# A gated MLP's entry on one Trainium2 core: last three tiles on ScalarE and VectorE, no zeroing of the sums, a later first down split

**Profile.** How to read it: one execution, slowest core, us unless ns; L and a number is a source line. 1 busy time by engine, 2 the same in 40 slices (tenths; PEclk the granted TensorE clock), 3 DMA queues, 4 the chain that set the end, 5 groups by cost and what they waited for, 6 DMA issues and landing times. The chain is left out here.

```text
span 1958.2 us, 25863 instructions
## 1 busy us (share of the span) xinstructions
PE 1803.3 (92%) x9865; PEld 1681.1 (86%) x9865; DVE 874.4 (45%) x1145; ACT 407.0 (21%) x633; POOL 625.8 (32%) x306
## 2 busy tenths in 40 slices
PE   5599988888888899999999879999999999999996
PEld 2499988778778799999978879999999999999994
DVE  1610233576566500122243465455454554554556
ACT  4332311222222301200044211101101101101103
POOL 1323332111111133233245353333432432432424
PEclk7699998899999899999989989999999999999998
DMA  9145331211111011121042210201101101101204
GB/s 370 37 157 204 135 105 54 78 42 28 39 39 33 22 49 43 52 62 48 16 140 94 89 60 27 65 20 44 55 20 54 54 21 54 54 21 54 86 21 155
DMA packets 141393, 137.05 MB, mean 70 GB/s; under 512 B 4515, under 2 KB 126610, under 8 KB 138258
## 3 DMA queue, kind: packets, MB, share of 16 engines
q1 hardware_dynamic: 138306, 124.40, 19.7%
q10 hardware_dynamic: 3024, 11.80, 1.5%
HBM read 116.99 MB, written 19.19 MB: 70 GB/s over the span
## 5 line engine op out<-in xcount | busy, mean ns | idle before, releaser
L171 PE MATMUL p_up<-h,wup_halves 128*128 128x384 f32 x3024 | 528.7, 335 | 10.3 <-DVEq L1683 10.0
L171 PEld LDWEIGHTS p_up<-h,wup_halves 128*128 128x128 f32 x3024 | 526.7, 188 | 11.7 <-issue 10.3
L155 POOL TENSOR_TENSOR ws_halves<-ws_raw,ones 128x1024 fp32r<-128x1024 f32 (+1 forms) x60 | 101.1, 1686 | 670.9 <-PE p_ring L171 265.7
L1809 PE MATMUL p_down<-w_down_halves,mlp_hidden 128*128 128x512 f32 x1188 | 275.9, 393 | 6.3 <-DVE mlp_hidden L1687 3.4
L1809 PEld LDWEIGHTS p_down<-w_down_halves,mlp_hidden 128*128 128x128 f32 x1188 | 223.5, 189 | 56.2 <-DVE middle L1693 6.9
L171 PE MATMUL p_mix<-h,ws_halves 128*128 128x384 f32 x1152 | 207.1, 339 | 10.6 <-SPq L123 6.8
L171 PEld LDWEIGHTS p_mix<-h,ws_halves 128*128 128x128 f32 x1152 | 204.6, 192 | 11.7 <-issue 11.7
L171 PE MATMUL p_ring<-h,ws_halves 128*128 128x384 f32 x864 | 189.3, 366 | 8.0 <-SPq L123 5.2
L1693 DVE TENSOR_TENSOR middle<-middle,p_down 128x512 f32<-128x512 f32 x198 | 135.5, 687 | 121.4 <-PE p_down L1809 118.2
L171 PEld LDWEIGHTS p_proj<-h,ws_halves 128*128 128x128 f32 x864 | 154.2, 193 | 22.8 <-ACT h L461 14.4
L155 POOL TENSOR_TENSOR wup_halves<-wup_raw,ones 128x1024 fp32r<-128x1024 f32 x42 | 80.6, 1920 | 290.1 <-PE p_up L171 278.8
(11 more groups left out here) (221 smaller groups left out, 1901.8 us busy)
## 6 DMA issues: line engine op xcount, KB each, us to landing
wup_raw<-w_up SPq DMA_DIRECT2D x42, 512.0 KB, 3.8
w_ada_slice<-w_ada SPq DMA_DIRECT2D x16, 1024.0 KB, 6.5
ws_raw<-w_in SPq DMA_DIRECT2D x28, 512.0 KB, 5.6
w_down_raw<-w_down SPq DMA_DIRECT2D x11, 1024.0 KB, 5.9
w_ada_first<-w_ada SPq DMA_DIRECT2D x8, 1024.0 KB, 10.5
ws_raw<-w_bgate SPq DMA_DIRECT2D x16, 512.0 KB, 4.1
k_logf_v_scratch<-middle ACTq DMA_DIRECT2D x12, 576.0 KB, 2.8
x_after_mixer_scratch<-x_tile_mid SPq DMA_DIRECT2D x9, 512.0 KB, 2.6
```

Source lines behind the costliest of these rows:

```text
L155: pool.tensor_tensor(hi, raw, ones[:, 0:1].unsqueeze(1).to_broadcast([P, k, P]), ALU.mult) \
L171: last = pe.matmul(out[:, 0:G], self.halves[:, s, a, kt * P:(kt + 1) * P], moving[:, b, kt, g * G:(g + 1) * G], start=(j == 0 and kt == 0) ...
L1809: last = pe.matmul(pdn[:, half, :], ff[:, a, f, t * P:(t + 1) * P], wd[:, b, f, half * HALF:(half + 1) * HALF], start=(j == 0 and f == 0), ...
```

**Starting point.**

| what | before |
|---|---|
| time, median of 3 runs | 1960.13 us (1955.56 to 1961.93) |
| the profiled execution | 1959.94 us, span 1958.2 us |
| TensorE busy | 1803.3 us, 92% |
| VectorE busy | 874.4 us, 45% |
| GpSimd busy | 625.8 us, 32% |
| ScalarE busy | 407.0 us, 21% |
| chain that ended last: up products (L171) | 26% of the span |
| chain that ended last: down products (L1809) | 13% of the span |

**Reference program.**

```python
def causal_dwconv(u, buf, w):
    L = u.shape[1]
    full = jnp.concatenate([buf.astype(u.dtype), u], axis=1)
    y = full[:, 0:L] * w[0]
    for k in range(1, CONV_W):
        y = y + full[:, k:k + L] * w[k]
    return y, full[:, -(CONV_W - 1):]
...
def conv_ffn(h, buf, w_up, conv_w, w_down):
    gate, val = jnp.split(h @ w_up, 2, axis=-1)
    gate, new_buf = causal_dwconv(gate, buf, conv_w)
    return (jax.nn.silu(gate) * val) @ w_down, new_buf
...
        x = x + gt1 * rmsnorm(m, g_post_mix[l])
        h = rmsnorm(x, g_pre_ffn[l]) * (1.0 + sc2) + sh2
        ff, fb = conv_ffn(h, fb_in[l], w_up[l], ffn_conv_w[l], w_down[l])
        x = x + gt2 * rmsnorm(ff, g_post_ffn[l])
```

**Patch.**

- Tiles 6, 7 and 8 are modulated by `last_modulate`, tile 7 into the buffer `xn[1]` and the others into `full`. Their high halves are copied by ScalarE and their low halves made by VectorE (`low_half`), one tile at a time; GpSimd does tiles 0 to 5.
- ScalarE is told to load the table of silu ahead of the first hidden tile.
- `out_sum` is no longer zeroed; the first turn's 18 down pieces are copied into it (`first_down`) instead of added. For that the second turn is taken out of VectorE's loop.
- On GpSimd, the first split of down weights waits until the first convolution has read its rows; the first turn is taken out of the loop.

```diff
--- before.py
+++ after.py
@@ -1379,7 +1379,9 @@
                 return pT[:, 1 - s]
-            last_tile = full[:, 0, :].rearrange("p (k t) -> p k t", t=P)
+            def last_full(t):
+
+                return (xn[1] if t == NPT - 1 else full[:, 0, :]).rearrange("p (k t) -> p k t", t=P)
             room = Q[:, :, :].rearrange("p h t -> p (h t)")
             gate = [room[:, n * D:(n + 1) * D] for n in range(2)]
@@ -1516,7 +1518,7 @@
                             z_lo(i * 2 + s + 4, s)
                             halves_of_h(pool, "mid", i, s, full)
                     z_lo(NPT, 0)
-                    for t in range(4, NPT):
+                    for t in range(4, NPT - 2):
                         halves_of_h(pool, "mid", t // 2, t % 2, full)
                     def up_tiles(u, f):
@@ -1532,7 +1534,11 @@
                         pool.wait_ge(sem("wd_hi"), g + 1)
                         pool.tensor_tensor(lo, wd_raw[:, :, :], f32(hi), ALU.subtract).then_inc(sem("wd_lo"), 1)
-                    with pool.Fori(0, TURNS - 1, 1) as g:
+                    up_tiles(0, 1)
+                    pool.wait_ge(sem("conv_read"), 2)
+                    down_tile(0)
+                    up_tiles(0, 2)
+                    with pool.Fori(1, TURNS - 1, 1) as g:
                         up_tiles(g * 2, 1)
                         down_tile(g)
                         up_tiles(g * 2, 2)
@@ -1586,8 +1592,10 @@
                     norms(NPT // 2 - 1, 1, None)
                     norms(NPT // 2, 0, None)
-                    act.wait_ge(sem("mid_h"), NT)
-                    act.activation(h[:, 0, :, NP_:], last_tile, ACT.Copy).then_inc(sem("mid_hi"), 1)
+                    for t in range(NPT - 2, NT):
+                        act.wait_ge(sem("mid_h"), t + 1)
+                        act.activation(h[:, 0, :, t * P:(t + 1) * P], last_full(t), ACT.Copy).then_inc(sem("mid_hi"), 1)
+                    act.preload_act_table_set("silu_and_others")
                     def hidden(g, f):
@@ -1650,12 +1658,35 @@
                             modulate(dve, "mid", i, s, t_slot(s), full, scale2, shift2)
                             residual(i + 1, s, False)
                     residual(NPT // 2, 0, True)
-                    for s in range(2):
-                        modulate(dve, "mid", NPT // 2 - 1, s, t_slot(s), full, scale2, shift2)
-                    modulate(dve, "mid", NPT // 2, 0, t_slot(0), full, scale2, shift2, sample=True)
-                    dve.wait_ge(sem("mid_h"), NT)
-                    dve.wait_ge(sem("mid_hi"), NT)
-                    dve.tensor_tensor(h[:, 1, :, NP_:], last_tile, f32(h[:, 0, :, NP_:]), ALU.subtract).then_inc(sem("mid_lo"), 1)
+                    def low_half(t):
+                        tok = slice(t * P, (t + 1) * P)
+                        dve.wait_ge(sem("mid_h"), t + 1)
+                        dve.wait_ge(sem("mid_hi"), t + 1)
+                        dve.tensor_tensor(h[:, 1, :, tok], last_full(t), f32(h[:, 0, :, tok]), ALU.subtract) \
+                            .then_inc(sem("mid_lo"), 1)
+
+                    def last_modulate(t, split):
+
+                        sample = t == NPT
+                        out, src = last_full(t), t_slot(t % 2).rearrange("p a (k t) -> p (a k) t", t=P)
+                        if sample:
+                            view = lambda ap: ap.rearrange("p k (b l) -> p k b l", l=LS)
+                            sc, sh = (m[:, :, 1:C].unsqueeze(3).to_broadcast([P, KD, NB, LS]) for m in (scale2, shift2))
+                        else:
+                            view = lambda ap: ap
+                            sc, sh = (m[:, :, 0:1].to_broadcast([P, KD, P]) for m in (scale2, shift2))
+                        dve.wait_ge(sem("mid_xT"), t + 3)
+                        dve.wait_ge(sem("mid_lo"), SLOTS + split)
+                        dve.tensor_tensor(view(out), view(src), sc, ALU.mult).then_inc(sem("mid_pT"), 1)
+                        dve.wait_ge(sem("mid_pT"), t + 3)
+                        dve.tensor_tensor(view(out), view(out), sh, ALU.add).then_inc(sem("mid_h"), 1)
+
+                    last_modulate(NPT - 2, NPT - 2)
+                    last_modulate(NPT - 1, NPT - 2)
+                    low_half(NPT - 2)
+                    last_modulate(NPT, NPT - 1)
+                    low_half(NPT - 1)
+                    low_half(NPT)
                     STEPS = 7
@@ -1696,15 +1727,23 @@
                         for n in range(DOWNS):
                             add_part(g, n)
-                    dve.memset(out_sum[:, :, :, :], 0.0).then_inc(sem("sum_zero"), 1)
+                    def first_down():
+                        for n in range(DOWNS):
+                            dve.wait_ge(sem("down_mm"), n + 2)
+                            dve.tensor_copy(out_sum[:, n // 2, n % 2, :], pdn[:, n % 2, :]).then_inc(sem("down_free"), 1)
+
                     dve.memset(U[:, 0:2], 0.0).then_inc(sem("u_zero"), 1)
                     dve.wait_ge(sem("u_zero"), 1)
-                    dve.wait_ge(sem("sum_zero"), 1)
                     hidden(0, 0)
                     low(0, 0)
                     hidden(0, 1)
                     low(0, 1)
-                    with dve.Fori(1, TURNS, 1) as g:
+                    hidden(1, 0)
+                    first_down()
+                    low(1, 0)
+                    hidden(1, 1)
+                    low(1, 1)
+                    with dve.Fori(2, TURNS, 1) as g:
                         hidden(g, 0)
                         add_down(g - 1)
                         low(g, 0)
```

**Forecast.** TensorE was taken to bound the stretch. Gains of 4.9 + 1.5 + 10.0 + 2.5 = 18.9 us, less 0.5 us for a longer gap, led to a forecast of 1941.5 us, between 1937.5 and 1947.

**Effect.** The edit saved 1.0% of the run time.

| what | before | after |
|---|---|---|
| time, median of 4 runs each | 1960.52 us (1955.56 to 1961.93) | 1937.90 us (1937.38 to 1940.27) |
| ratio after / before, 95% interval | | 0.9895 (0.9876 to 0.9914) |
| the profiled execution | 1959.94 us, span 1958.2 us | 1937.49 us, span 1935.8 us |
| first up product (L1781, L1820) starts | 1094.37 us | 1090.38 us |
| first down product (chain: L1809, L1848) | 1190.13 us | 1167.46 us |

The entry became 18.68 us shorter, and the first up product already came 3.99 us earlier; from the first down product to the end of the span, both kernels take about the same (768.1 and 768.3 us). The spans differ by 22.4 us.

A forecast was written before the change was run, and what follows sets the result against it.

The forecast's parts named there:

- the first hole of TensorE: At the entry, TensorE's wait for the low half of tile 8: 4.9 us, forecast to be given back whole.
- the slow matmuls behind it: Behind the first hole, 48 matmuls took 10.15 us against 8.60 before it: 1.5 us of clock to gain.
- the second hole: At the entry, TensorE's wait for the first convolution and product on VectorE: 10.0 us, forecast to be given back whole.
- its slow matmuls: TensorE's matmuls at slow clock behind the second hole: about 2.5 us to gain.
- a longer wait at the first up split: A longer gap where TensorE meets the first up split at full speed: 0.5 us taken off the gain.
- the last tiles would be ready before TensorE asked: Low half of tile 8 done near 1109.2 us; TensorE's group ahead runs until 1112.2, so it never waits.
- the convolution would be over in time beside the two up splits alone: Convolution over by about 1128 us, product near 1131, before TensorE asks for the bank at about 1133.5.
- The weight given to the zeroing: On VectorE, the convolution ending the second hole was said to have stood behind 7.7 us of zeroing.
- The clock: TensorE's granted clock before the change: 0.61 right behind the second hole, 1.00 soon after; about 2.5 us to gain.
- The prediction's way to end on the other side: GpSimd, delayed by convolution and down split, delivers up halves late, and code stalls at fetching: over 25 us together, about 1968 us.

**Why the prediction was right.**

Forecast was 1941.5 us, 18.6 us below the 1960.13 us that it started from (its sum gave 18.4 us). The median was 1937.9 us, and 1940.1 us when the changed kernel was run again (ratios 0.9895 and 0.9910, whose 95% intervals, 0.9876 to 0.9914 and 0.9891 to 0.9928, both hold the forecast's 1941.5 / 1960.13 = 0.9905). The main cause is the place of the first down split on GpSimd: moved alone in the kernel before, it shortened the entry of the MLP, from the first up product to the first down product, from 95.76 to 83.78 us and the kernel to 0.9930 (0.9913 to 0.9946) of its time. The rest is the path of the last three tiles, which alone gave 7.25 us of entry, ratio 0.9941 (0.9925 to 0.9958).

- The sum was 4.9 + 1.5 for the first hole of TensorE (before the last tile is ready) and the slow matmuls behind it, 10.0 + 2.5 for the second hole (while VectorE does the first convolution) and its slow matmuls, less 0.5 for a longer wait at the first up split: 18.4 us. From the traces before and after, the entry gave: the first hole 4.94; matmuls around it 1.85 (two groups of 48 took 8.60 and 10.15 us, and together now 16.90); the second hole 9.99; matmuls around it 2.30 (12.78 + 39.74 against 50.22 us for the same 288); the wait for the first up split 0.40 more (0.76 against 0.36). That is 18.68 us, the whole difference of the entries (95.76 and 77.08 us).
- That the last tiles would be ready before TensorE asked was right: forecast 3.0 us early, they were 3.1 us early (the last low half ended 14.6 us after the first up product started, and half of the 96 matmuls behind were done at 17.7 us). A tile had waited for GpSimd's two copies of the one before (1.90 and 2.43 us) and the handovers; with ScalarE and VectorE and a second buffer, tile 8 waits for nothing.
- That the convolution would be over in time beside the two up splits alone was right: forecast 11.7 us after TensorE's gate group ended, measured 12.1 us after ScalarE began to drain it, and the value bank was free at 1127.18 us, 2.6 us before TensorE wanted it (at 1129.8: 1117.24 us and 72 of the 288 matmuls that took 50.22 us).
- The weight given to the zeroing was wrong in its reason. The prediction listed the 7.7 us of zeroing, which stood ahead of the convolution, as part of what made the second hole. In the kernel before the gate rows were drained at 1125.76 us and the zeroing ended at 1126.58 us, so only 0.8 us of it lay behind the drain. Left out alone it changed nothing (1.0004, 0.9993 to 1.0015), and put back into the changed kernel it changed nothing either (entry 76.77 against 77.08 us, ratio to before 0.9888 against 0.9895 and 0.9910). It was worth 3.3 us of entry in one setting, with the new tile path and the early split (88.51 to 85.25 us). The sum didn't suffer, as it priced the hole and not the zeroing.
- The cause of the second hole was contention. While GpSimd splits a tile, a convolution step on VectorE that has started behind it ends only after the split does. With the down split put back early in the changed kernel, two steps of 128 elements took 8.23 us beside the down splits of 3.60 and 4.56 us, where they take 0.74 us in the changed kernel while GpSimd waits; the entry went from 77.08 to 85.25 us. The Trainium skill, page "SBUF — State Buffer", section "SBUF: two separate sides", says that a GpSimd operation and a VectorE operation with two inputs in SBUF, or in a two-port mode, contend for one shared pair of ports: the one that starts first has it for the whole instruction, and the other blocks. By that rule each step that is left waits out one split, and the trace agrees; it agrees also in that the product with the value rows, which has one input in PSUM, took 1.35 us both beside a down split in the changed kernel and without one before.
- The clock was as forecast: before, 0.61 of full speed was granted in the 5 us window behind the second hole (1151 to 1156 us) and 1.00 after it; in the changed kernel 1.00 in the same window, where TensorE had not stopped. Behind the first hole it was 0.65 (1117.12 to 1122 us). The Trainium skill, page "TensorE: Matmul & The Clock Gate", Part 1, has the chip gate the clock by how busy the array has recently been; the dips behind the idle times, and their absence without, agree.
- The prediction's way to end on the other side, up halves late from GpSimd and a stall at fetching, did not show. In the changed kernel TensorE's waits from the entry to 1945 us were 0.8 us for the up split, and 3.4 and 3.0 us for VectorE in the down products, and these last two are the same before.
- The 4 us more in the first comparison are not the change's. The first up product started at 1094.4 us before, and at 1090.4 and 1094.3 us in two profiles of the changed kernel, and it lay between 1090.4 and 1096.7 us in all eight profiles taken; the entry was 77.08 us in both of the changed kernel. So the first median, 1937.9 us, came near the lower end of the forecast range (1937.5 us) by chance of the run; by the entry alone the gain is 18.7 us.

What remains open: the early load of silu's table was not tried by itself. It ended 7.5 us before ScalarE's next operation in the changed kernel (1104.95 and 1112.43 us), where a load before stood ahead of the first drain for 1.28 us. Two kernels without the zeroing and with the early split differ in the tile path and this load; the second hole is 9.30 us in the one with the old tiles and 6.43 us in the one with the new, where the convolution starts 1.28 us earlier against GpSimd's splits. This points to the load, and no run shows it alone. Behind the entry the load shows no gain: before, ScalarE loaded a table 22 times in the MLP (1.28 us each, twice in a turn), and in the changed kernel once, ahead of it, and yet the stretch from the first down product to the end took 768.1 and 768.3 us. The copies in place of additions were only tried together with leaving the zeroing out.

**What to carry to other kernels.**

When a VectorE chain gates TensorE, look at what GpSimd runs beside it: a long GpSimd operation with slack of its own belongs behind the chain. Here that took a wait on one semaphore, and done alone it was worth 12 us of entry, where leaving out 7.7 us of VectorE work ahead of the chain was worth none. Price a hole by what ends it, and then test each contributor alone: a chain whose steps are paced by another engine ends with that engine, and with the zeroing left out alone, the convolution started 3.5 us earlier against GpSimd's splits and ended 0.7 us earlier, as its end still waited for the same split. Add the slow matmuls behind a hole to its price, here 2.3 us on 10.0 and 1.9 us on 4.9.

**What the runs showed of the hardware that was not expected.**

- VectorE's slowdown beside GpSimd is by whole operations and hits short ones hardest: in the changed kernel the reads of 16 and 3 parameters a partition took 0.18 and 0.16 us beside an idle GpSimd, and with the tile part alone, where they met its up splits, 2.14 and 1.92 us.
- It goes both ways: GpSimd's first low up split took 2.43 us with the tile part alone, and 2.75 us in the changed kernel, where the convolution's long steps ran beside it; the second took 2.43 and 3.29 us.
- VectorE stood 1.87 us between its last low half and the zeroing with nothing to wait for that the profile shows, in every kernel that has the zeroing (before, and three variants); without it the next operation followed at once. The traces don't say what it was doing.
